# The width-3 depthwise convolution of a ConvFFN: three diagonal matmuls replaced by three vector instructions

## The chip, the cores and the metric

The kernel runs on all 8 cores of one Trainium2 chip. Every core does the same program on its own data: one prompt of 2048 tokens and 16 decode sequences of 8 tokens (128 rows). No core talks to another. The time is the device time in microseconds of the slowest core.

## The reference, cut to what matters

One decoder layer: a norm, an input projection, a gated convolution branch and a window attention branch, a merge, a second norm, and then the ConvFFN that the change touches.

```python
def _causal_conv(u, buf, w):            # width 3, per channel
    full = jnp.concatenate([buf, u], axis=1)
    y = full[:, 0:t] * w[0]
    for tap in range(1, 3):
        y = y + full[:, tap:tap + t] * w[tap]
    return y, full[:, t:]

h2 = _rmsnorm(x, norm2_g) * (1.0 + sc2) + sh2
a, val = jnp.split(h2 @ w_up, 2, axis=-1)          # 1024 -> 2 x 2816
ac, new_ffn = _causal_conv(a, ffn_buf, ffn_conv_w)
x = x + g2 * ((gelu(ac) * val) @ w_down)           # 2816 -> 1024
```

## The kernel before, in words

Activations lie transposed: channels on the 128 partitions, tokens along the free dimension. The 2176 tokens of a core go through in three chunks. Chunks 0 and 1 hold 768 prompt tokens in two groups of 512 and 256 tokens. Chunk 2 holds a group of 512 prompt tokens and one of 128 decode tokens (kind "s"). All stages of a layer run for one chunk before the next chunk starts.

The ConvFFN up stage (the loop over `jf` from L892) makes the 2816 channels in 22 blocks of 128. A block loads 512 KB of weights through a ring of three buffers (`ring_load`, issued by POOL), and then treats its two token groups one after the other:

- PE: 8 matmuls for `a` into PSUM bank `bA` and 8 for `val` into `bV` (both L396).
- ACT: L912 copies `bA` as bf16 into `uext` (for decode tokens L918 into `aes`), which has two columns of history in front. L902 or, in chunk 0, the memset L904 sets this history on DVE, and L942 saves it for the next chunk. In chunk 2 DVE also copies a few columns out of PSUM (L915, L920) for the state outputs.
- PE: three matmuls with a diagonal 128x128 weight and `uext` shifted by one column each time (L931), which add up in a third bank `bU`. DVE makes the three diagonals per block from the identity (L897).
- ACT: L935 takes Gelu of `bU` into `ge`. DVE: L937 multiplies `bV` by `ge` into `AR`.

After the 22 blocks the down projection (L1004) runs 22 matmuls per group and output block over `AR`. In chunk 2, transposes of the saved state (L950) come between the two on PE.

Each engine executes its instructions strictly in the order in which `P.op` lists them, and `Prog` puts a semaphore wait in front of an instruction whose input or buffer another instruction still holds. Only PE skips such waits on itself: a DVE instruction that reads what the DVE instruction before it wrote waits for that one's semaphore. `alloc` hands out the 8 PSUM banks in turn.

Of the kernel before, what the change touches and what calls it, by code (L numbers as in the profile page):

```python
# [8 lines left out]
AF = mybir.ActivationFunctionType  # L9
ALU = mybir.AluOpType  # L10
# [4 lines left out]
NJF = 22  # L15
# [119 lines left out]
def build_nc():  # L135
# [41 lines left out]
    with ExitStack() as st:  # L177
# [73 lines left out]
        def alloc():  # L251
            b = state["bank"]
            state["bank"] = (b + 1) % 8
            return b
# [6 lines left out]
        def PS(b):  # L261
            return "ps%d" % b
# [215 lines left out]
        for ci, ch in enumerate(CHUNKS):  # L478
# [413 lines left out]
            for jf in range(NJF):  # L892
                r_ = ring_load(wup_t[jf], 2048)
                wv_ = ring[r_][:, 0:2048].rearrange("p (k t n) -> p k t n", k=8, t=2)
                ds_ = jf % 2
                for tap in range(3):
                    P.op("dve", lambda e, ds_=ds_, tap=tap, jf=jf: e.tensor_scalar(  # L897
                        out=dgc[ds_][:, tap, :], in0=ident_b[:], scalar1=vecB[:, tap * NJF + jf:tap * NJF + jf + 1], scalar2=None,
                        op0=ALU.mult), r=["ident_b", "vecB"], w=["dgc%d" % ds_])
                us = jf % 2  # L900
# [4 lines left out]
                for gi, (g0, n, kind) in enumerate(groups):  # L905
# [11 lines left out]
                    else:  # L917
# [4 lines left out]
                            r=[PS(bA)], w=["fst:%d" % jf])  # L922
                    bU = alloc()
                    for tap in range(3):
                        if kind == "p":
                            rhs = uext[us][:, g0 + tap:g0 + tap + n]
                            rk = [ukey, "uh%d" % us] + (["u:%d:%d" % (us, gi - 1)] if gi > 0 else [])
                        else:
                            rhs = aes[:, jf, :, tap:tap + 8]
                            rk = [ukey, "aes_h"]  # L930
                        P.op("pe", lambda e, ds_=ds_, tap=tap, rhs=rhs, bU=bU, n=n: e.matmul(  # L931
                            ps[:, bU, 0:n], lhsT=dgc[ds_][:, tap, :], rhs=rhs, start=(tap == 0), stop=(tap == 2)),
                            r=["dgc%d" % ds_] + rk, w=[PS(bU)])
                    gs_ = (jf * 2 + gi) % 2
                    P.op("act", lambda e, gs_=gs_, n=n, bU=bU: e.activation(out=ge[gs_][:, 0:n], in_=ps[:, bU, 0:n], func=AF.Gelu),  # L935
                         r=[PS(bU)], w=["ge%d" % gs_])
                    P.op("dve", lambda e, gs_=gs_, jf=jf, g0=g0, n=n, bV=bV: e.tensor_tensor(  # L937
# [193 lines left out]
```

How the kernel before makes its waits and increments, by code:

```python
            def body(eng, ops=ops, e=e):  # L111
                seen = {}
                for o in ops:
                    need = {}
                    for x in o.deps:
                        s = gsem[x.dma] if x.dma is not None else sems[x.eng]
                        key = id(s)
                        if x.count > seen.get(key, 0):
                            if key not in need or need[key][1] < x.count:
                                need[key] = (s, x.count)
                    for key, (s, cnt) in need.items():
                        eng.wait_ge(s, cnt)
                        seen[key] = cnt
                    ins = o.fn(eng)
                    if o.dma is not None:
                        ins.then_inc(gsem[o.dma], 16)
                    elif o.signal:
                        ins.then_inc(sems[e], 1)
                if e == "sp":
                    for g, lst in self.dma_groups.items():
                        eng.wait_ge(gsem[g], 16 * len(lst))
```

## Time and profile before

| what | value |
|---|---|
| runs of the kernel before | 1745.21, 1748.38 and 1930.48 us, median 1748.38 us |
| profiled execution | 1745.56 us; its span on the slowest core is 1744.0 us (1.6 us lie around it) |
| spans of the eight cores | 1729.2 to 1744.0 us |
| granted PE clock, mean by core | 0.903 to 0.919 of full speed |
| PE, DVE, ACT busy, share of the span | 81%, 31%, 29% |

The spans of the cores lie within one per cent, so one core, the slowest, stands for all. Shares of busy time are means over very different stages; what a change in the up stage is worth has to be read inside that stage. Its three passes lie at about 406 to 540 us, 943 to 1077 us and 1540 to 1666 us.

### The profile page before, as it was taken

The page shows a single profiled execution, that of the slowest core. Times are in us where ns is not written, and L with a number is a line of the kernel's source. Part 1 is how long each engine was busy: PE and PEld are TensorE (multiplying, and loading weights), DVE is VectorE, ACT ScalarE, POOL GpSimd, SP SyncE. Part 2 cuts the span into 40 slices and gives each one's busy share as a digit, 9 for nine tenths or more (in the row PEclk, how much of TensorE's full clock was granted, in tenths as well). Part 3 has the DMA queues.
Part 4 walks back from the last instruction along what each step waited for, and adds up shares of the span by engine and source line. Part 5 has one row for each costly group of instructions (what it writes and reads, how often), then busy time and mean ns, then how long its engine had stood idle before and what let it go on. Part 6 is the DMA issues. An engine that isn't in the chain of part 4 may idle for free.

```text
span 1744.0 us, 28423 instructions; the slowest of 8 cores (1729.2 to 1744.0 us)
## 1 busy us (share of the span) xinstructions
PE 1417.1 (81%) x10666; PEld 852.3 (49%) x10666; DVE 542.2 (31%) x1370; ACT 511.7 (29%) x831; POOL 115.4 (7%) x208
## 2 busy tenths in 40 slices
PE   0488888788999858988996999955429899779996
PEld 0345555454655445555554665632218555445553
DVE  0224442143332222454234332123101443443322
ACT  0333441134331143444115332043121442322212
POOL 0000000000000000000000000001040000000000
PEclk9999999898999968999998999976756999979997
DMA  8724358852556641434543556641861456425571
GB/s 152 147 53 73 56 96 134 151 93 49 85 85 108 110 145 30 74 55 73 100 82 49 86 85 101 111 138 14 138 58 38 75 99 122 76 49 97 91 131 67
DMA packets 50439, 156.05 MB, mean 89 GB/s; under 512 B 20952, under 2 KB 23896, under 8 KB 43552
## 3 DMA queue, kind: packets, MB, share of 16 engines
q0 software_dynamic: 43584, 130.59, 45.3%
q1 hardware_dynamic: 6720, 23.63, 4.3%
q8 instruction: 88, 1.44, 0.3%
q14 instruction: 47, 0.39, 0.1%
HBM read 274.83 MB, written 13.89 MB: 166 GB/s over the span
## 4 chain that ended last, share of the span: by engine, by line
PE 71%; DMA 10%; ACT 9%; DVE 5%; issue 4%; POOL 0%; DVEq 0%; ACTq 0%; SPq 0%; POOLq 0%
PE ps L396 46%; PE ps L1004 9%; PE ps L931 4%; DMA ring<-wmg_t 3%; DMA kcd<-ck 2%; ACT hT L338 2%; PE ps L630 2%; PE ps L346 2%; ACT pT L600 2%; ACT hT L364 2%; DMA xl<-xin 1%; PE ps L713 1%; DVE tmp L360 1%; DVE pT L603 1%; PE ps L984 1%
## 5 line engine op out<-in xcount | busy, mean ns | idle before, releaser
L396 PE MATMUL ps<-hT,ring 128*128 128x512 bf16 (+2 forms) x4608 | 788.3, 325 | 26.5 <-DMA ring<-wmg_t 16.6
L396 PEld LDWEIGHTS ps<-hT,ring 128*128 128x128 bf16 x4608 | 422.0, 100 | 339.5 <-issue 66.5
L396 PE MATMUL ps<-arena,ring 128*128 128x512 bf16 (+2 forms) x1152 | 185.3, 317 | 0.0
L1004 PE MATMUL ps<-arena,ring 128*128 128x512 bf16 (+2 forms) x1056 | 162.7, 317 | 0.0
L937 DVE TENSOR_TENSOR arena<-ps,ge 128x512 bf16<-128x512 f32 (+2 forms) x132 | 70.8, 536 | 236.7 <-ACT ge L935 166.3
L396 PEld LDWEIGHTS ps<-arena,ring 128*128 128x128 bf16 x1152 | 105.2, 98 | 73.3 <-issue 0.6
L1004 PEld LDWEIGHTS ps<-arena,ring 128*128 128x128 bf16 x1056 | 96.0, 98 | 66.3
L935 ACT ACTIVATE ge<-ps 128x512 bf16<-128x512 f32 (+2 forms) x132 | 62.4, 473 | 169.4 <-PE ps L931 164.0
L346 PE MATMUL ps<-hT,ones_b 128*128 128x512 bf16 (+2 forms) x144 | 37.4, 425 | 86.4 <-ACT hT L338 86.4
L338 ACT ACTIVATE hT<-xT 128x4096 bf16<-128x4096 f32 (+2 forms) x18 | 46.8, 2614 | 202.1 <-DVE xT L384 199.6
L384 DVE SCALAR_TENSOR_TENSOR xT<-ps,modT,xT 128x512 f32<-128x512 f32 (+1 forms) x80 | 50.9, 643 | 154.8 <-PE ps L1004 128.9
L931 PE MATMUL ps<-uext,dgc 128*128 128x512 bf16 x330 | 76.2, 340 | 10.3 <-ACT uext L912 5.7
L912 ACT ACTIVATE uext<-ps 128x512 bf16<-128x512 f32 x110 | 56.4, 512 | 95.4 <-PE ps L396 95.4
L600 ACT ACTIVATE pT<-ps 128x1024 bf16<-128x1024 f32 (+1 forms) x68 | 64.1, 943 | 48.4 <-PE ps L593 46.1
L360 DVE TENSOR_TENSOR tmp<-xT,rstd 128x512 f32<-128x512 f32 (+2 forms) x96 | 50.2, 535 | 82.8 <-ACT rstd L351 70.0
L865 DVE TENSOR_TENSOR t<-ps,sga 128x512 bf16<-128x512 f32 (+2 forms) x48 | 25.7, 536 | 158.8 <-PE ps L396 158.2
L861 ACT ACTIVATE sga<-ps 128x512 bf16<-128x512 f32 (+2 forms) x48 | 22.7, 473 | 172.9 <-PE ps L396 172.8
L346 PEld LDWEIGHTS ps<-hT,ones_b 128*128 128x128 bf16 x144 | 15.8, 122 | 103.9 <-issue 99.2
L267 POOL DMA_DIRECT2D ring<-wup_t x66 | 34.9, 528 | 462.0 <-PE ps L931 255.5
L630 PE MATMUL ps<-pT,vsb 128*64 128x128 bf16 x496 | 34.0, 224 | 38.5 <-DVE pT L603 38.5
L364 ACT ACTIVATE hT<-tmp,modT 128x512 bf16<-128x512 f32 (+1 forms) x80 | 54.6, 723 | 13.3 <-DVE tmp L360 11.7
L603 DVE TENSOR_TENSOR pT<-pT,Dp_sb 128x1024 bf16<-128x1024 bf16 (+1 forms) x68 | 43.9, 645 | 43.5 <-ACT pT L600 41.9
(140 smaller groups left out, 1122.5 us busy)
## 6 DMA issues: line engine op xcount, KB each, us to landing
ring<-wup_t POOLq DMA_DIRECT2D x66, 512.0 KB, 5.5
ring<-wmg_t POOLq DMA_DIRECT2D x24, 1024.0 KB, 9.2
ring<-wcv_t POOLq DMA_DIRECT2D x24, 768.0 KB, 7.5
ring<-wdn_t POOLq DMA_DIRECT2D x24, 704.0 KB, 6.7
ring<-wada_t POOLq DMA_DIRECT2D x12, 1024.0 KB, 10.5
xl<-xin SPq DMA_DIRECT2D x17, 512.0 KB, 4.0
y<-xs SPq DMA_DIRECT2D x17, 512.0 KB
ring<-wq_t POOLq DMA_DIRECT2D x6, 1024.0 KB, 8.3
```

The source lines that it names most:

```text
L338: P.op("act", lambda e, g0=g0, n=n: e.activation(out=hT[:, :, g0:g0 + n], in_=xT[:, :, g0:g0 + n], func=AF.Square), r=xk_, w=hk_)
L346: P.op("pe", lambda e, kc=kc, g0=g0, n=n, b=b: e.matmul(ps[:, b, 0:n], lhsT=ones_b[:], rhs=hT[:, kc, g0:g0 + n], start=(kc == 0), stop=(kc ...
L360: P.op("dve", lambda e, kc=kc, g0=g0, n=n, tb=tb: e.tensor_tensor(out=tmp[tb][:, 0:n], in0=xT[:, kc, g0:g0 + n], in1=rstd[:, 0:n], op=ALU. ...
L364: P.op("act", lambda e, kc=kc, g0=g0, n=n, tb=tb: e.activation(out=hT[:, kc, g0:g0 + n], in_=tmp[tb][:, 0:n], func=AF.Identity, scale=modT ...
L396: P.op("pe", lambda e, kc=kc, l_=l_, r2_=r2_, b=b, n=n: e.matmul(ps[:, b, 0:n], lhsT=l_, rhs=r2_, start=(kc == 0), stop=(kc == 7)), r=[wke ...
L600: P.op("act", lambda e, sp_=sp_, lo=lo, hi=hi, pslot=pslot: e.activation(out=pT[pslot][:, lo:hi], in_=ps[:, 2 * sp_:2 * sp_ + 2, :].rearra ...
L603: P.op("dve", lambda e, lo=lo, hi=hi, pslot=pslot, hk=hk: e.tensor_tensor(out=pT[pslot][:, lo:hi], in0=pT[pslot][:, lo:hi], in1=Dp[:, hk * ...
L630: P.op("pe", lambda e, dst=dst, half=half, lc=lc, lhs=lhs, pslot=pslot, c0_=c0_, ki=ki, lastk=lastk: e.matmul(dst[half * 64:(half + 1) * 6 ...
L931: P.op("pe", lambda e, ds_=ds_, tap=tap, rhs=rhs, bU=bU, n=n: e.matmul(ps[:, bU, 0:n], lhsT=dgc[ds_][:, tap, :], rhs=rhs, start=(tap == 0) ...
L935: P.op("act", lambda e, gs_=gs_, n=n, bU=bU: e.activation(out=ge[gs_][:, 0:n], in_=ps[:, bU, 0:n], func=AF.Gelu), r=[PS(bU)], w=["ge%d" % ...
L937: P.op("dve", lambda e, gs_=gs_, jf=jf, g0=g0, n=n, bV=bV: e.tensor_tensor(out=AR[:, jf, g0:g0 + n], in0=ps[:, bV, 0:n], in1=ge[gs_][:, 0: ...
L1004: P.op("pe", lambda e, kc=kc, g0=g0, n=n, b=b, ld_=ld_: e.matmul(ps[:, b, 0:n], lhsT=ld_, rhs=AR[:, kc, g0:g0 + n], start=(kc == 0), stop= ...
```

## The change

The diagonals and the three matmuls go. DVE computes the three taps from the same `uext` or `aes` columns: a multiplication by the first weight (TENSOR_SCALAR, bf16 to f32, into `C_sb`), then two multiply-and-add instructions (SCALAR_TENSOR_TENSOR, the first f32 in place in `C_sb`, the second from `C_sb` to bf16 in `B_sb`). ACT's Gelu then reads `B_sb` in SBUF in place of a PSUM bank. A group uses two PSUM banks in place of three.

```diff
-                ds_ = jf % 2
-                for tap in range(3):
-                    P.op("dve", lambda e, ds_=ds_, tap=tap, jf=jf: e.tensor_scalar(
-                        out=dgc[ds_][:, tap, :], in0=ident_b[:], scalar1=vecB[:, tap * NJF + jf:tap * NJF + jf + 1], scalar2=None,
-                        op0=ALU.mult), r=["ident_b", "vecB"], w=["dgc%d" % ds_])
...
-                    bU = alloc()
-                    for tap in range(3):
...
-                        P.op("pe", lambda e, ds_=ds_, tap=tap, rhs=rhs, bU=bU, n=n: e.matmul(
-                            ps[:, bU, 0:n], lhsT=dgc[ds_][:, tap, :], rhs=rhs, start=(tap == 0), stop=(tap == 2)),
-                            r=["dgc%d" % ds_] + rk, w=[PS(bU)])
                     gs_ = (jf * 2 + gi) % 2
-                    P.op("act", lambda e, gs_=gs_, n=n, bU=bU: e.activation(out=ge[gs_][:, 0:n], in_=ps[:, bU, 0:n], func=AF.Gelu),
-                         r=[PS(bU)], w=["ge%d" % gs_])
+                    if kind == "p":
+                        taps = [uext[us][:, g0 + tap:g0 + tap + n] for tap in range(3)]
+                        accv, outv = C_sb[gs_][:, 0:n], B_sb[gs_][:, 0:n]
+                        rk = [ukey, "uh%d" % us] + (["u:%d:%d" % (us, gi - 1)] if gi > 0 else [])
+                    else:
+                        taps = [aes[:, jf, :, tap:tap + 8] for tap in range(3)]
+                        accv, outv = sview(C_sb[gs_][:, 0:n]), sview(B_sb[gs_][:, 0:n])
+                        rk = [ukey, "aes_h"]
+                    wcol = [vecB[:, tap * NJF + jf:tap * NJF + jf + 1] for tap in range(3)]
+                    P.op("dve", lambda e, accv=accv, taps=taps, wcol=wcol: e.tensor_scalar(
+                        out=accv, in0=taps[0], scalar1=wcol[0], scalar2=None, op0=ALU.mult),
+                        r=rk + ["vecB"], w=["C_sb%d" % gs_])
+                    P.op("dve", lambda e, accv=accv, taps=taps, wcol=wcol: e.scalar_tensor_tensor(
+                        out=accv, in0=taps[1], scalar=wcol[1], in1=accv, op0=ALU.mult, op1=ALU.add),
+                        r=rk + ["vecB", "C_sb%d" % gs_], w=["C_sb%d" % gs_])
+                    P.op("dve", lambda e, accv=accv, outv=outv, taps=taps, wcol=wcol: e.scalar_tensor_tensor(
+                        out=outv, in0=taps[2], scalar=wcol[2], in1=accv, op0=ALU.mult, op1=ALU.add),
+                        r=rk + ["vecB", "C_sb%d" % gs_], w=["B_sb%d" % gs_])
+                    P.op("act", lambda e, gs_=gs_, n=n: e.activation(out=ge[gs_][:, 0:n], in_=B_sb[gs_][:, 0:n], func=AF.Gelu),
+                         r=["B_sb%d" % gs_], w=["ge%d" % gs_])
                     P.op("dve", lambda e, gs_=gs_, jf=jf, g0=g0, n=n, bV=bV: e.tensor_tensor(
                         out=AR[:, jf, g0:g0 + n], in0=ps[:, bV, 0:n], in1=ge[gs_][:, 0:n], op=ALU.mult),
                         r=[PS(bV), "ge%d" % gs_], w=[ARK(jf, gi)])
```

The same kind of diagonal matmul in the gated convolution branch (L780) stays.

## Rows read from the trace of the kernel before

**Rows 1.** The page, its line of busy time by engine over the span.
```profile
PE 1417.1 (81%) x10666; PEld 852.3 (49%) x10666; DVE 542.2 (31%) x1370; ACT 511.7 (29%) x831; POOL 115.4 (7%) x208
```

**Rows 2.** Windows of two up stages: length, busy PE, PEld, DVE, ACT, POOL, clock, DMA.
```profile
406.00:540.00 134.00, 133.95 (x819) 80.86 (x820) 39.84 (x148) 43.31 (x87) 11.10 (x21) 0.99 0.52 86
...
1540.00:1662.00 122.00, 115.00 (x808) 63.64 (x809) 43.76 (x178) 35.82 (x86) 11.09 (x21) 0.97 0.53 92
```

**Rows 3.** Chain that ended last, chunk 0, pieces nineteen blocks apart: start, length.
```profile
416.78 3.45 PE ps L396 x16
...
534.14 3.45 PE ps L396 x16
```

**Rows 4.** Timeline of one block, chunk 0: start, length, engine, [idle before <-releaser].
```profile
491.55 0.43 DVE L937 TENSOR_TENSOR arena<-ps,ge 128x256 bf16<-128x256 f32 x1 [1.24 <-ACT ge L935]
491.89 0.16 DVE L942 COPY ahalo<-uext 128x2 bf16<-128x2 bf16 x1
491.96 0.97 DVE L897 TENSOR_SCALAR dgc<-ident_b,vecB 128x128 bf16<-128x128 bf16 x3
...
492.88 0.06 DVE L904 MEMSET uext<- 128x2 bf16 x1
...
495.10 0.60 ACT L935 ACTIVATE ge<-ps 128x512 bf16<-128x512 f32 x1 [1.78 <-PE ps L931]
495.80 0.69 DVE L937 TENSOR_TENSOR arena<-ps,ge 128x512 bf16<-128x512 f32 x1 [2.86 <-ACT ge L935]
```

**Rows 5.** DVE groups by line and shape: count | busy, mean ns | idle before.
```profile
L897 DVE TENSOR_SCALAR dgc<-ident_b,vecB 128x128 bf16<-128x128 bf16 x198 | 49.9, 252 | 14.4 <-DVE dgc L897 0.4
L937 DVE TENSOR_TENSOR arena<-ps,ge 128x512 bf16<-128x512 f32 x66 | 45.7, 692 | 179.4 <-ACT ge L935 109.0 <-PE ps L396 62.0 <-ACT aes L918 8.3
L937 DVE TENSOR_TENSOR arena<-ps,ge 128x256 bf16<-128x256 f32 x44 | 18.7, 425 | 51.0 <-ACT ge L935 51.0
...
L972 DVE SCALAR_TENSOR_TENSOR xT<-xT,vecA,rstd 128x512 f32<-128x512 f32 x24 | 16.2, 744 | 22.5 <-ACT rstd L351 22.5
...
L902 DVE COPY uext<-ahalo 128x2 bf16<-128x2 bf16 x44 | 7.3, 165 | 0.0
...
L972 DVE SCALAR_TENSOR_TENSOR xT<-xT,vecA,rstd 128x256 f32<-128x256 f32 x16 | 6.5, 479 | 16.8 <-ACT rstd L351 16.8
...
L434 DVE TENSOR_SCALAR modT<-modT 128x256 f32<-128x256 f32 x2 | 0.6, 294 | 0.2
...
L286 DVE CAST ident_b<-ident_f 128x128 bf16<-128x128 f32 x1 | 0.2, 227 | 3.2 <-DMA ident_f<-ident 3.2
```

**Rows 6.** ACT groups by line and shape that read SBUF: the same columns.
```profile
L351 ACT ACTIVATE rstd<-rs 128x512 f32<-128x512 f32 x9 | 5.7, 630 | 1.1 <-ACT rs L349 0.4
...
L351 ACT ACTIVATE rstd<-rs 128x256 f32<-128x256 f32 x6 | 2.5, 416 | 0.6
```

**Rows 7.** Timeline at both ends of the three up stages.
```profile
405.33 0.58 ACT L912 ACTIVATE uext<-ps 128x512 bf16<-128x512 f32 x1
...
406.94 1.28 ACT L935 ACT_TABLE_LOAD   x1 [1.03 <-PE ps L931]
...
540.15 6.11 PE L1004 MATMUL ps<-arena,ring 128*128 128x512 bf16 x33
...
943.05 0.58 ACT L912 ACTIVATE uext<-ps 128x512 bf16<-128x512 f32 x1
...
1077.12 2.10 PE L1004 MATMUL ps<-arena,ring 128*128 128x512 bf16 x9
...
1541.54 0.97 DVE L897 TENSOR_SCALAR dgc<-ident_b,vecB 128x128 bf16<-128x128 bf16 x3
...
1665.86 6.36 PE L1004 MATMUL ps<-arena,ring 128*128 128x512 bf16 x45
```

**Rows 8.** Windows of 4 us in chunk 0's attention stage, the columns of rows 2.
```profile
148.00:152.00 4.00, 4.00 (x18) 1.72 (x17) 1.47 (x6) 1.15 (x3) 0.53 (x1) 0.58 0.18 19
...
172.00:176.00 4.00, 1.97 (x22) 1.53 (x19) 2.23 (x5) 2.45 (x4) 0.00 (x0) 1.00 0.00 0
```

More of the change, by code:

```diff
@@ L922, in build_nc @@
                             r=[PS(bA)], w=["fst:%d" % jf])
-                    bU = alloc()
-                    for tap in range(3):
[L925 to L930, printed above, removed]
-                        P.op("pe", lambda e, ds_=ds_, tap=tap, rhs=rhs, bU=bU, n=n: e.matmul(
-                            ps[:, bU, 0:n], lhsT=dgc[ds_][:, tap, :], rhs=rhs, start=(tap == 0), stop=(tap == 2)),
-                            r=["dgc%d" % ds_] + rk, w=[PS(bU)])
```

## The prediction, made before the changed kernel ran

> **What bounds the kernel now.** I read the page's line of busy time first [rows 1]: PE 81%, DVE 31%, ACT 29%. That invites the thought that DVE has room for three more instructions per group. The windows of the up stage come next [rows 2]: in chunk 0 PE is busy for 133.95 of 134 us at a granted clock of 0.99, while DVE works 39.84 us and ACT 43.31 us. So PE alone bounds this stage. The chain that ended last gives its pace [rows 3]: two pieces 19 blocks apart start at 416.78 and 534.14, thus 117.36 / 19 = 6.18 us a block. A block has 19 matmuls per group, 3 of them taps; without these PE would need 16/19 of 6.18, or 5.20 us. That is the offer: 0.98 us a block, some 21.5 us in chunk 0, as much in chunk 1, and 3/19 of about 120 us, 19 us, in chunk 2; 62 us in all, if nothing else comes late.
>
> The timeline of one block then shows how the work is chained [rows 4]. DVE multiplies (L937) only when ACT's Gelu is done: the Gelu of 512 columns starts at 495.10, takes 0.60 and the multiply starts at 495.80, 0.10 after its end. Before, this chain hung beside PE and nobody waited for it. In the changed code it is a loop of its own: DVE makes three taps, then its next instruction in order is the multiply, which waits for Gelu, which waits for the third tap. The taps of the next group stand behind the multiply in DVE's queue. So DVE idles for every Gelu, and the sum that matters is not DVE's busy time but the round trip.
>
> **The new chain, part by part.** The prices of a handover: the three L897 depend on one another and take 0.97 us for 3 x 0.252 [rows 4, 5], so a dependent DVE instruction starts (0.97 - 0.756) / 2 = 0.107 us after the end of the one before it. ACT to DVE was 0.10. I take 0.11 for every handover, also from DVE to ACT. Independent DVE instructions overlap instead: L937 of 256 columns takes 0.425, yet L942 starts 0.34 after it, and L942 (0.16) is followed after 0.07 [rows 4, 5].
>
> The Trainium skill speaks against this price (VectorE: DVE Perf Modes, section "The DRAIN you can't avoid"): it has eight vector copies take the same time with a semaphore after each as with one after the last, so that a dependence costs nothing. By that rule each DVE-to-DVE handover would fall from +0.11 to the overlap of -0.085; the trace disagrees, with 0.36 from start to start for an L897 that waits, against 0.07 for a 0.16 us copy followed by one that does not. The rule is a rival below.
>
> The two multiply-and-adds: L972 is the same instruction, all in SBUF: 0.744 at 512 columns, 0.479 at 256 [rows 5], so about 1.035 ns a column and 0.347 at 128. One operand is now bf16; I take no gain from that.
>
> The first tap (bf16 in, f32 out, scalar from a column) has no row. Bounds: at L972's slope, 0.746 and 0.48; at half of that slope, with a fixed 0.213 (L972's 0.744 less 512 x 1.035 ns), 0.48 and 0.346 (0.28 at 128). L434, one f32 tensor and a scalar, takes 0.294 for 256, and L286, which changes the type, 0.227 for 128; L937, two operands, needs 0.425 for 256 [rows 5]. Single operands from SBUF go at the half slope, mixed types too, so I take the low end.
>
> Gelu now reads SBUF: L351, an ACT instruction on SBUF, takes 0.630 and 0.416 [rows 6], against 0.60 out of PSUM [rows 4]; 0.31 at 128 by the same slope.
>
> Group of 512: 0.48 + 0.11 + 0.744 + 0.11 + 0.744 + 0.11 + 0.63 + 0.11 = 3.04 until the multiply starts; the next DVE instruction follows 0.61 later (0.692 less the overlap): 3.645. Group of 256: 0.346 + 0.11 + 0.479 + 0.11 + 0.479 + 0.11 + 0.416 + 0.11 + 0.34 = 2.50. Between blocks: L942 0.07, then L902 0.165 + 0.11 [rows 5], as the first tap reads what it writes; in chunk 0 the memset's 0.06 in its place [rows 4]. ACT's copy into `uext` for the next group runs behind the Gelu in the shadow of the multiply and these copies, so it costs nothing in chunks 0 and 1; uncovered it would cost up to 0.6. Block: **6.385 us in chunk 0, 6.49 in chunk 1**, both above the old 6.18. In chunk 2: 3.645 + 0.11 (L920) for the 512; for the 128, 1.61 to the end of Gelu; then the short multiply (0.29 by the slope) no longer covers the `uext` copy: 0.50 more for it, 0.11, and L915's start 0.08: 2.30. Block: 6.055.
>
> What goes away: the taps and the weight loads on PE, and L897, 3 x 0.36 us of DVE work, which lay in DVE's idle time. What moves: weight loads of the ring are issued by POOL when PE frees a buffer, now earlier; their landing was hidden and stays so. PE, with two banks a group, can run four groups ahead and then waits for `bV`, which the multiply frees. Its matmuls are late for nobody.
>
> **The ends of the stage.** The down projection can begin before the last block is done: its first 21 matmuls need blocks 0 to 20 only. Chunk 0 [rows 7]: `uext` is ready at 405.91, the first tap starts at 406.02, the first Gelu adds a table load of 1.28, which PE's work used to cover. After 21 x 6.385 and 3.04 + 0.69 for the last 512 group plus a handover the 22nd matmul may start at 545.23. Before, L1004 began at 540.15 and its 22nd was due 21 x 0.2156 = 4.53 later [rows 3, 7], at 544.68. So +0.55. Chunk 1 [rows 7]: 943.63 + 0.11 + 1.28 + 21 x 6.49 + 3.84 = 1085.15 against 1077.12 + 4.53: +3.5. Chunk 2 [rows 7]: the first tap starts when L897 no longer stands ahead of it, 1541.54 + 0.28. PE must first do the transposes of L950, and these need L920 of the last block, behind the 21st round: 1541.82 + 1.28 + 21 x 6.055 + 3.85 = 1674.1, then 0.8 of transposes; or, if their banks are those of the last group, its multiply at about 1676 and up to 2.4 of transposes. L1004 starts between 1674.9 and 1678.5, against 1665.86: I take the middle, +10.8.
>
> PE then stands still for 4 to 8 us ahead of the 22nd matmul (in chunk 2 ahead of the transposes). Such a pause costs clock: after one of 2.5 us the granted clock was 0.58 over 4 us of solid work, elsewhere a stretch with PE busy for 1.97 of 4 us kept 1.00 [rows 8]. That bounds it at 0 and 0.42 x 4 = 1.7 us; I take 1.7 for each chunk, since these pauses are longer.
>
> **Sum:** 0.55 + 3.5 + 10.8 + 3 x 1.7 = 20 us. Against the profiled execution's 1745.56 that is **1765 us**, 1.1% slower. The undisturbed runs lie at 1745.2 and 1748.4, so this execution stands for them, at their lower end.
>
> **Rivals.**
> - *PE stays the bound and the kernel gets faster.* The place is DVE's wait for Gelu. Without it (0.11 + 0.63 + 0.11 and 0.636, each plus the overlap) a block of chunk 1 would take 6.49 - 1.66 = 4.83 us, under PE's 5.20, and the 62 us would come in full: 1684 us. It decides as soon as the round trip is under 6.18. The share of DVE [rows 1] speaks for it, the order of DVE's queue against it. A weaker form is the rule on dependences above: five handovers a block less 0.195 each (four in chunk 2) give 5.41, 5.51 and 5.275, hence 58 us off my sum: 1707 us. Together 5%.
> - *The first tap runs at the full slope.* Plus 0.40 a block in chunks 0 and 1 and 0.33 in chunk 2, 24.5 us: 1790 us. 14%. L434 and L286 speak against it.
> - *Handovers cost more,* since one instruction now carries two or three waits. At 0.17 each, nine a block, 0.54 us more over 64 blocks: 35 us, 1800 us. 8%.
> - *PE's clock falls.* PE now pauses about 0.6 us in every group. It decides from a mean granted clock of 5.20 / 6.4 = 0.81 downward; at 0.75 a block takes 6.93, some 30 us more: 1795 us. The attention stage, where PE rests in pauses like these, kept 1.00 [rows 8]. 5%.
>
> The Trainium skill has this last one as a rule (TensorE: Matmul & The Clock Gate, section "A second HAM failure mode: psum-queue depth-cycling"): a PE that idles briefly between groups while its PSUM banks cycle swings between the two clock levels. The 1.00 in rows 8 does not bear it out for pauses of this size.
>
> **How the numbers follow.** My forecast has 68%, the rivals 5, 14, 8 and 5. Unknowns inside the forecast (no clock loss, -5; handovers at 0.10, -6; the transposes at either end, 2 each way; 0.02 more a handover, +11) put it at 1752 to 1779. With the slow first tap and a margin at both ends for what no row shows, the range is 1746 to 1794; the rest, some 18%, lies beyond. Two per cent, 1710.6 and 1780.5, is about what a measurement of this kernel can tell from no change. Faster: 0.05. Slower takes the slow tap, the dear handovers, the clock, less the cases in which these come only in part: 0.22. Within: 0.73.
>
> **What will show it.** In the profile after, DVE in the up stage should be busy about 73% (4.72 of 6.49 us) and stand before L937 waiting for Gelu, some 0.6 to 0.85 us in every group; the chain of waits should name DVE and ACT there, PE no more; blocks of 6.4, 6.5 and 6.05 us; the first tap at 0.48; PE busy for about 0.8 of the stage, its pauses ended by L937, at a clock near 1. A block near 5.2 us would prove the round trip wrong, one at 6.8 the first tap or the handovers; a clock below 0.8 the fourth rival.

## The result and the profile after

The changed kernel takes 1776.82 us (median of 9 runs), the kernel before 1748.39 (median of 10 on the same chip). Some runs of most versions are several per cent slower, with a lower granted clock on one half of the chip; medians here and below are of all runs, ratios of the others alone. The ratio is **1.017, 95% interval 1.0137 to 1.0202**: slower by 1.7%, about 29.7 us. The forecast was 1765 us, 20 us more than before. The profiled execution of the changed kernel took 1778.19 us, 32.6 more than that of before. Lines move with the change: L928 is the first tap, L931 and L934 are the multiply-and-adds, L937 is now Gelu, L939 the multiply (before L937), L907 the copy into `uext`, L897 or L899 the history, L944 its saving, L910 and L915 the state copies of chunk 2, L952 the transposes and L1006 the down projection.

The page, its line of busy time, and the chain that ended last by engine, first after and then before:
```profile
PE 1381.5 (78%) x10270; PEld 821.0 (46%) x10270; DVE 702.5 (40%) x1568; ACT 504.7 (28%) x831; POOL 115.5 (7%) x208
...
PE 53%; DVE 17%; ACT 11%; DMA 10%; issue 7%; DVEq 1%; ACTq 0%; POOL 0%; SPq 0%; POOLq 0%
...
PE 71%; DMA 10%; ACT 9%; DVE 5%; issue 4%; POOL 0%; DVEq 0%; ACTq 0%; SPq 0%; POOLq 0%
```
PE lost 396 matmuls and 35.6 us of work against [rows 1], yet the span grew. DVE, which rose only from 31% to 40%, now holds 17% of the chain in place of 5%. What it stands for shows in the waits (engine, what waited for whom: us in total, times, longest):
```profile
ACT ge L937 <- DVE B_sb L934: 302.0, 129, 3.1
...
DVE arena L939 <- ACT ge L937: 77.3, 97, 2.1
...
PE ps L396 <- DVE arena L939: 36.5, 31, 1.4
```
Gelu waits for the third tap, the multiply for Gelu, and PE for the multiply. The windows of the three up stages, with the columns of [rows 2]:
```profile
412.00:555.00 143.00, 123.56 (x703) 69.50 (x702) 94.67 (x213) 40.73 (x89) 11.71 (x22) 0.95 0.51 86
...
956.00:1100.00 144.00, 117.77 (x702) 67.21 (x702) 96.77 (x214) 40.59 (x88) 11.63 (x22) 0.99 0.50 85
1560.00:1699.00 139.00, 98.95 (x696) 53.31 (x694) 90.51 (x239) 37.19 (x90) 11.63 (x22) 0.96 0.50 88
```
No engine is full. PE, which worked without a break in chunk 0 [rows 2], is busy 86%, 82% and 71%; DVE 66%, 67% and 65%. If no engine is full, the stage must be bound by waits, and a loop of them is the candidate. The timeline of one block of chunk 0 shows it (start, length, engine, [idle before <-releaser]); it stands against [rows 4]:
```profile
479.00 0.42 DVE L939 TENSOR_TENSOR arena<-ps,ge 128x256 bf16<-128x256 f32 x1 [0.61 <-PE ps L396]
479.34 0.16 DVE L944 COPY ahalo<-uext 128x2 bf16<-128x2 bf16 x1
479.44 0.06 DVE L899 MEMSET uext<- 128x2 bf16 x1
479.70 0.49 DVE L928 TENSOR_SCALAR C_sb<-uext,vecB 128x512 f32<-128x512 bf16 x1 [0.20 <-DVE uext L899]
480.29 0.75 DVE L931 SCALAR_TENSOR_TENSOR C_sb<-uext,vecB,C_sb 128x512 f32<-128x512 bf16 x1
481.15 0.75 DVE L934 SCALAR_TENSOR_TENSOR B_sb<-uext,vecB,C_sb 128x512 bf16<-128x512 bf16 x1
...
482.05 0.63 ACT L937 ACTIVATE ge<-B_sb 128x512 bf16<-128x512 bf16 x1 [2.66 <-DVE B_sb L934]
...
482.85 0.69 DVE L939 TENSOR_TENSOR arena<-ps,ge 128x512 bf16<-128x512 f32 x1 [0.95 <-ACT ge L937]
483.46 0.34 DVE L928 TENSOR_SCALAR C_sb<-uext,vecB 128x256 f32<-128x256 bf16 x1
...
483.69 5.36 PE L396 MATMUL ps<-hT,ring 128*128 128x512 bf16 x32 [1.23 <-DVE arena L939]
```
From 479.70 on the work walks in single file: tap, tap, tap on DVE, Gelu on ACT while DVE idles 0.95 us, multiply on DVE, and only then the taps of the next group. PE stands 1.23 us, gets its bank back from the multiply, and does the 32 matmuls of a whole block in one go.

The first and the last multiply of 512 columns of a chunk give the pace; for chunk 0 they are:
```profile
417.13 0.69 DVE L939 TENSOR_TENSOR arena<-ps,ge 128x512 bf16<-128x512 f32 x1 [2.10 <-ACT ge L937]
...
555.00 0.69 DVE L939 TENSOR_TENSOR arena<-ps,ge 128x512 bf16<-128x512 f32 x1 [0.95 <-ACT ge L937]
```
They are 21 blocks apart: 137.87 / 21 = **6.565 us** a block, where it was 6.18 [rows 3]. In chunk 1 the same two instructions start at 960.88 and 1099.40, **6.596** a block, in chunk 2 at 1563.46 and 1692.22, **6.131**.

The groups by line and shape (count | busy, mean ns | idle before), against [rows 5, 6]:
```profile
L931 DVE SCALAR_TENSOR_TENSOR C_sb<-uext,vecB,C_sb 128x512 f32<-128x512 bf16 x66 | 49.6, 752 | 6.9
...
L937 ACT ACTIVATE ge<-B_sb 128x512 bf16<-128x512 bf16 x66 | 41.5, 629 | 165.9 <-DVE B_sb L934 165.9
...
L928 DVE TENSOR_SCALAR C_sb<-uext,vecB 128x512 f32<-128x512 bf16 x66 | 32.1, 486 | 10.1 <-DVE uext L899 3.2 <-DVE uext L897 3.2 <-ACT uext L907 2.5
...
L934 DVE SCALAR_TENSOR_TENSOR B_sb<-uext,vecB,C_sb 128x256 bf16<-128x256 bf16 x44 | 21.3, 484 | 4.6
```
Each instruction costs within 2% of what the prediction took for it. The price of the work is not what went wrong.

The ends of the stages, against [rows 7]:
```profile
412.15 0.58 ACT L907 ACTIVATE uext<-ps 128x512 bf16<-128x512 f32 x1
...
555.84 5.71 PE L1006 MATMUL ps<-arena,ring 128*128 128x512 bf16 x24 [4.87 <-DVE arena L939]
...
1100.24 4.00 PE L1006 MATMUL ps<-arena,ring 128*128 128x512 bf16 x17 [5.03 <-DVE arena L939]
...
1695.18 4.02 PE L952 MATMUL ps<-ident_f,fst 128*34 128x128 f32 x22 [11.68 <-DVE arena L939]
...
1699.80 1.45 PE L1006 MATMUL ps<-arena,ring 128*128 128x512 bf16 x6 [0.60 <-ACT xs L957]
```
The down projection does 21 matmuls from 546.27 on and then stands 4.87 us for the 22nd, until the multiply of the last block is done; in chunk 1 it is 5.03. In chunk 2 the transposes stand 11.68 us, for the multiply of the last group. And PE comes back slow: the 22 transposes run at a granted clock of 0.62. The window from the 22nd matmul of chunk 0 to the next norm, columns of [rows 2]:
```profile
555.84:610.00 54.16, 54.16 (x320) 32.42 (x321) 10.96 (x20) 0.42 (x1) 3.70 (x7) 0.95 0.56 99
```
The same 320 matmuls took 51.32 us at a granted clock of 1.00 before (544.68 to 596.00).

**Where the 32.6 us went.** On the slowest core, from the first `uext` copy to the next norm (ACT, L338, at 596.06 and 1133.03 before, 610.00 and 1153.58 after): chunk 0 596.06 - 405.33 = 190.73 before and 610.00 - 412.15 = 197.85 after, +7.1; chunk 1 (943.05 and 955.83 to those) 189.98 and 197.75, +7.8. Chunk 2, from the last L372 of the norm (1541.33 before, 1558.61 after) to the next norm (1713.56 before, 1747.49 after): 172.23 and 188.88, +16.7. Together 31.6 of 32.6 us: the loss lies in the three up stages and their ends. The stretches between them differ as well (the first stage begins 6.8 us later, the other three stretches are 1.2 to 3.3 us shorter), but in sum by 1 us only.

### The profile page after: what moved, and what is told of

Same layout as the page of the kernel before. It is cut to its first block, busy times and chain, and to the rows that moved or that the text cites. A ratio compares the mean times of both kernels' runs of the same rounds, so it can differ in the third digit from the quotient of the medians.

```text
span 1776.7 us, 28064 instructions; the slowest of 8 cores (1757.0 to 1776.7 us)
## 1 busy us (share of the span) xinstructions
PE 1381.5 (78%) x10270; PEld 821.0 (46%) x10270; DVE 702.5 (40%) x1568; ACT 504.7 (28%) x831; POOL 115.5 (7%) x208
## 4 chain that ended last, share of the span: by engine, by line
PE 53%; DVE 17%; ACT 11%; DMA 10%; issue 7%; DVEq 1%; ACTq 0%; POOL 0%; SPq 0%; POOLq 0%
PE ps L396 33%; PE ps L1006 9%; DVE C_sb L931 4%; DVE B_sb L934 4%; ACT ge L937 3%; DMA ring<-wmg_t 3%; DVE C_sb L928 2%; DMA kcd<-ck 2%; PE ps L630 2%; DVE arena L939 2%; PE ps L346 2%; ACT pT L600 2%; ACT hT L338 2%; ACT hT L364 2%; DVE tmp L360 2%
## 5 line engine op out<-in xcount | busy, mean ns | idle before, releaser
L396 PE MATMUL ps<-arena,ring 128*128 128x512 bf16 (+2 forms) x1152 | 195.7, 329 | 0.0
L1006 PE MATMUL ps<-arena,ring 128*128 128x512 bf16 (+2 forms) x1056 | 167.8, 323 | 10.5 <-DVE arena L939 9.9
L937 ACT ACTIVATE ge<-B_sb 128x512 bf16<-128x512 bf16 (+2 forms) x132 | 66.6, 505 | 302.0 <-DVE B_sb L934 302.0
L396 PEld LDWEIGHTS ps<-arena,ring 128*128 128x128 bf16 x1152 | 108.4, 101 | 80.0 <-issue 22.5
L1006 PEld LDWEIGHTS ps<-arena,ring 128*128 128x128 bf16 x1056 | 97.8, 100 | 80.2 <-issue 12.7
L939 DVE TENSOR_TENSOR arena<-ps,ge 128x512 bf16<-128x512 f32 (+2 forms) x132 | 70.7, 536 | 102.6 <-ACT ge L937 77.3
L338 ACT ACTIVATE hT<-xT 128x4096 bf16<-128x4096 f32 (+2 forms) x18 | 46.8, 2614 | 205.1 <-DVE xT L384 202.2
L931 DVE SCALAR_TENSOR_TENSOR C_sb<-uext,vecB,C_sb 128x512 f32<-128x512 bf16 x110 | 70.9, 645 | 11.5
L934 DVE SCALAR_TENSOR_TENSOR B_sb<-uext,vecB,C_sb 128x512 bf16<-128x512 bf16 x110 | 70.9, 644 | 11.5
```

The costliest lines, as they stand in the source:

```text
L338: P.op("act", lambda e, g0=g0, n=n: e.activation(out=hT[:, :, g0:g0 + n], in_=xT[:, :, g0:g0 + n], func=AF.Square), r=xk_, w=hk_)
L396: P.op("pe", lambda e, kc=kc, l_=l_, r2_=r2_, b=b, n=n: e.matmul(ps[:, b, 0:n], lhsT=l_, rhs=r2_, start=(kc == 0), stop=(kc == 7)), r=[wke ...
L931: P.op("dve", lambda e, accv=accv, taps=taps, wcol=wcol: e.scalar_tensor_tensor(out=accv, in0=taps[1], scalar=wcol[1], in1=accv, op0=ALU.m ...
L934: P.op("dve", lambda e, accv=accv, outv=outv, taps=taps, wcol=wcol: e.scalar_tensor_tensor(out=outv, in0=taps[2], scalar=wcol[2], in1=accv ...
L937: P.op("act", lambda e, gs_=gs_, n=n: e.activation(out=ge[gs_][:, 0:n], in_=B_sb[gs_][:, 0:n], func=AF.Gelu), r=["B_sb%d" % gs_], w=["ge%d ...
L1006: P.op("pe", lambda e, kc=kc, g0=g0, n=n, b=b, ld_=ld_: e.matmul(ps[:, b, 0:n], lhsT=ld_, rhs=AR[:, kc, g0:g0 + n], start=(kc == 0), stop= ...
```

## The experiments

The theory is that of the prediction: DVE's queue in order makes taps, Gelu and multiply a loop, and the loop is the bound. Its rivals: DVE is too slow for the work in itself; single prices are off (a dependence costs nothing, an extra instruction only its own time); PE or its clock sets the pace. "Stage" means below the time from the first Gelu's table load to the next norm, mean over eight cores: 188.58, 188.26 and 169.50 us before, 194.07, 194.71 and 186.38 in the changed kernel. All ratios are to the kernel before.

To move single steps the loop over blocks and groups was cut into functions: `up_A` holds the matmuls, ACT's copy into `uext` or `aes` and the state copies, `up_B` the history, the three taps and Gelu, `up_C` the multiply, `up_H` the saving of the history. The changed kernel is A, B, C, H for every group. One thing more changes by the cut, in chunk 2 alone: the history now stands behind the first state copy in DVE's queue, where it stood ahead of it. Experiment 8 gives its price, some 5 us; experiments 1 to 3 have the same order and can carry as much in chunk 2. The diffs of experiments 1 and 2 are against this loop.

**1. The multiply one group later** (`late_multiply`).
```diff
             for k, u in enumerate(units):
                 up_A(*u)
                 up_B(*u)
-                up_C(*u)
+                if k > 0:
+                    up_C(*units[k - 1])
                 up_H(*u)
+            up_C(*units[-1])
```


> The changed kernel with the multiply of a group (L939) put one group later in the vector engine's queue: it now comes after the three taps of the next group. The order of the other engines stays, so the scalar engine still copies the next group's uext only after the Gelu of this group. Theory (the round trip vector - scalar - vector bounds the stage): the wait for Gelu is no longer ahead of the multiply, but the next first tap waits for Gelu plus the uext copy, so a block costs 3.27 + 2.69 = 5.96 us in chunks 0 and 1 in place of 6.57, and 5.6 in place of 6.12 in chunk 2; the time falls from 1777 to about 1739. Rival 1 (the vector engine's work itself, not its waiting, bounds the stage): no change, 1777. Rival 2 (the tensor engine or its clock bounds the stage): no change, 1777.


Measured: 1756.13 us, ratio 1.0059 (1.0024 to 1.0095). It gained 21 us on the changed kernel, not the whole 38. Stages: 184.77, 185.35 and 184.14, so chunk 2 hardly moved. Timelines, a narrow tap of chunk 0 and then the step from a group of 512 to the one of 128 in chunk 2:
```profile
474.15 0.35 DVE L940 TENSOR_SCALAR C_sb<-uext,vecB 128x256 f32<-128x256 bf16 x1 [0.82 <-ACT uext L909]
...
1600.84 0.63 ACT L949 ACTIVATE ge<-B_sb 128x512 bf16<-128x512 bf16 x1 [2.86 <-DVE B_sb L946]
...
1601.38 0.26 ACT L915 ACTIVATE aes<-ps 128x128 bf16<-128x128 f32 x1
1601.81 0.19 DVE L917 COPY fst<-ps 128x32 f32<-128x32 f32 x1 [0.92 <-PE ps L396]
1601.91 0.28 DVE L940 TENSOR_SCALAR C_sb<-aes,vecB 128x128 f32<-128x128 bf16 x1
```
The multiply no longer waits, but the first tap still does: ACT's copy (L909 into `uext`, L915 into `aes`) stands behind the Gelu of the group before. The loop is shorter by the multiply, and it is still a loop through ACT. In chunk 2 the state copies (L917, L912 there) stand in DVE's queue as well, ahead of the taps, and start only behind ACT's copy of the same bank: L917 comes 0.17 us after the end of L915, although its line names PE, whose values ACT had read before. The 512-column tap of chunk 0 starts at 470.79 and 476.84, a block of 6.05 where 5.96 was expected.

**2. The copies one group earlier** (`early_copy`): order A of the next group, B, C, H.
```diff
             for k, u in enumerate(units):
-                up_A(*u)
+                if k == 0:
+                    up_A(*u)
+                if k + 1 < len(units):
+                    up_A(*units[k + 1])
                 up_B(*u)
                 up_C(*u)
                 up_H(*u)
```


> The changed kernel with the matmuls and the uext copy of group g+1 put ahead of the taps and the Gelu of group g in program order, and the multiply left where it was. Theory: the vector engine still stands before its multiply until Gelu is done, so a block stays at 6.57 us in chunks 0 and 1; only chunk 2, where the uext copy was not covered by the short multiply, gains about 0.2 us a block: 1772 to 1777. Rival (the copies on the scalar engine come too late and bound the stage): the time falls by 20 us or more.


Measured: 1779.8 us, ratio 1.0175 (1.0104 to 1.0246); stages 193.17, 194.02 and 186.18. In chunks 0 and 1 nothing to speak of, as expected: in the changed kernel the copy lies in the shadow of the multiply. The 0.2 us a block expected of chunk 2 did not come (186.18 against 186.38); the changed order of history and state copy weighs against it there, so this run does not show what the copy costs in chunk 2.

**3. Both moves** (`both`): A of the next group, B, C of the group before, H.


> Both reorderings at once: uext copy of group g+1 ahead of the Gelu of group g, multiply of group g-1 behind the taps of group g. Nothing is left out. Theory: the vector engine never waits for Gelu; its own work is about 4.95 us a block in chunks 0 and 1, less than the tensor engine's 5.20, so the tensor engine bounds the stage again and the full offer of 62 us against the kernel before comes in, less a few us at the ends: 1690, range 1683 to 1705. Rival 1 (the vector engine's work bounds it): a block stays near 6.5 us, 1770 or more. Rival 2 (tensor clock falls when it pauses): a granted clock below 0.9 in the stage and 1720 or more.


Measured: 1715.16 us, ratio 0.9811 (0.9712 to 0.9909), where 1690 was expected. The window of 100 us in chunk 0, columns of [rows 2]:
```profile
420.00:520.00 100.00, 100.00 (x615) 60.08 (x614) 81.84 (x194) 36.60 (x76) 10.09 (x19) 1.00 0.63 108
```
PE is busy all the time at a granted clock of 1.00 (2.4 GHz), and a block takes 5.20 us (ACT's copy of 512 columns starts at 476.19 and 481.39): PE's own 16/19 of the old 6.18. DVE does the same instructions as in the changed kernel, 82% busy, and nobody waits for it. So DVE is fast enough, and the rivals of DVE's speed and of PE's clock fall here. Stages: 163.54, 163.32, but 182.93 in chunk 2, where the block is still 5.94 (wide taps start at 1567.75 and 1573.69). Its timeline names what is late:
```profile
1570.04 0.63 ACT L949 ACTIVATE ge<-B_sb 128x512 bf16<-128x512 bf16 x1 [2.83 <-DVE B_sb L946]
...
1570.57 0.58 ACT L909 ACTIVATE uext<-ps 128x512 bf16<-128x512 f32 x1
1571.26 0.16 DVE L912 COPY fst<-ps 128x2 f32<-128x2 f32 x1 [1.11 <-ACT uext L909]
1571.33 0.28 DVE L940 TENSOR_SCALAR C_sb<-aes,vecB 128x128 f32<-128x128 bf16 x1
```
`up_A` contains the state copy L912 of two columns. Drawn forward with the rest, the copy of the next group stands on DVE ahead of the taps of this one, and it starts only after ACT's copy of the same bank, which stands behind Gelu. A 0.16 us instruction closes the loop again.

**4. The state copies behind their own taps** (`both_fst`), else as 3.
```diff
             def up_A(jf, gi):
...
-                    if last and gi == len(groups) - 2:
-                        P.op("dve", lambda e, n=n, bA=bA, jf=jf: e.tensor_copy(out=fst[:, jf, 32:34], in_=ps[:, bA, n - 2:n]),
...
             def up_B(jf, gi):
...
+                if kind == "p" and last:
+                    P.op("dve", lambda e, n=n, bA=bA, jf=jf: e.tensor_copy(out=fst[:, jf, 32:34], in_=ps[:, bA, n - 2:n]),
```
Only the first of the two state copies is printed; the other moves with it.

> Both reorderings, and the small copies out of PSUM for the state outputs (chunk 2 only) moved from ahead of the taps of the group before to behind the taps of their own group. Nothing is left out. Theory: in the run with both reorderings chunk 2 kept 6.0 us a block because the copy of group g+1 stands in the vector engine's queue ahead of the taps of group g and waits for the scalar engine's uext copy, which waits for Gelu; with the copies moved, the vector engine's own work in chunk 2 is about 4.5 us a block and the tensor engine bounds it at 4.6, some 32 us less: 1683, range 1675 to 1695. Rival (chunk 2 is bound by something else, such as the 128-column groups or the banks): 1705 or more.


Measured: **1687.11 us, ratio 0.9657 (0.9632 to 0.9681)**, as expected; stages 163.32, 163.95 and 151.15. Chunk 2, its timeline:
```profile
1572.51 0.15 DVE L948 COPY fst<-ps 128x2 f32<-128x2 f32 x1
1572.58 0.28 DVE L966 TENSOR_TENSOR arena<-ps,ge 128x128 bf16<-128x128 f32 x1
1572.69 0.63 ACT L944 ACTIVATE ge<-B_sb 128x512 bf16<-128x512 bf16 x1 [2.62 <-DVE fst L948]
1572.78 0.28 DVE L935 TENSOR_SCALAR C_sb<-aes,vecB 128x128 f32<-128x128 bf16 x1
```
DVE no longer idles ahead of the tap at 1572.78. From one L948 to the next (1577.03) it is 4.52 us in place of 5.94; up to 5 of the 32 us that chunk 2 gains are the history's, which no longer stands behind a state copy. This version is faster than both kernels: the move of the taps to DVE is worth 3.4%, once DVE's queue is put in the right order.

**5. No convolution at all** (`no_taps`).
```diff
-                        taps = [uext[us][:, g0 + tap:g0 + tap + n] for tap in range(3)]
...
-                    P.op("dve", lambda e, accv=accv, taps=taps, wcol=wcol: e.tensor_scalar(
...
+                        rv, gv, rk = uext[us][:, 2 + g0:2 + g0 + n], ge[gs_][:, 0:n], [ukey, "uh%d" % us]
...
+                    P.op("act", lambda e, gv=gv, rv=rv: e.activation(out=gv, in_=rv, func=AF.Gelu),
+                         r=rk, w=["ge%d" % gs_])
```


> The changed kernel without any taps: the scalar engine takes Gelu straight from the uext copy, so the convolution is left out. It measures what the tensor engine offers when the diagonal matmuls are gone and nothing replaces them. Theory: a block takes the tensor engine's 5.20 us in chunks 0 and 1 and about 4.65 in chunk 2, 62 us less than the kernel before: 1686, range 1680 to 1695. Rival (the three matmuls cost less than their share because the stage has another bound, such as the weight loads): more than 1705.


Measured: 1669.37 us, ratio 0.9549 (0.9488 to 0.9610), below the 1680 to 1695 expected. Stages 165.69, 165.64 and 146.39: 68.6 us less than before, against 62 by the working of the prediction. Without taps the first Gelu of a stage also comes sooner. Taken from the last write of the norm's output `hT` to the next norm, mean over eight cores, the three stages fall from 553.6 to 480.5 us, by 73.1 of the 77.2 us by which the mean span falls. The other 4.1 us lie outside the stages and stay unexplained (1183.6 us before, 1179.5 here, 1181.1 to 1184.3 in the other versions). What follows: with PE free of the taps the stage runs at PE's pace (busy for 100.00 us from 420 to 520 at a granted clock of 1.00). Taken in the same way, chunks 0 and 1 last 166.8 and 167.5 us in version 4 and 166.8 both times here: in the right order the taps on DVE cost less than 1 us there. In chunk 2 it is 153.9 against 146.8. There a block of version 4 takes 4.52 us, in which DVE waits for no other engine, against 4.35 here (ACT's wide copies start at 1565.64 and 1569.99); so in chunk 2 DVE's own work sets the pace of version 4.

**6. Taps of the wide groups on PE, of the narrow ones on DVE** (`split`).
```diff
+                ds_ = jf % 2
+                for tap in range(3):
+                    P.op("dve", lambda e, ds_=ds_, tap=tap, jf=jf: e.tensor_scalar(
+                        out=dgc[ds_][:, tap, :], in0=ident_b[:], scalar1=vecB[:, tap * NJF + jf:tap * NJF + jf + 1], scalar2=None,
...
-                    if kind == "p":
+                    if gi == 0:
+                        bU = alloc()
...
+                            P.op("pe", lambda e, ds_=ds_, tap=tap, rhs=rhs, bU=bU, n=n: e.matmul(
```


> The changed kernel with the taps of the wide groups (512 columns) back on the tensor engine as diagonal matmuls, and only those of the narrow groups (256, in chunk 2 128) on the vector engine. Nothing is left out. Theory: one Gelu a block still lies in the vector engine's queue behind taps, but the round trip of a narrow group is only about 2.6 us and the vector engine has some 1.2 us to spare in a block, so the tensor engine bounds it with 16 + 3 wide and 16 narrow matmuls: 5.85 us a block in chunks 0 and 1, 5.3 in chunk 2, 19 us less than the kernel before: 1727, range 1718 to 1738. Rival (any tap on the vector engine ahead of its multiply makes the round trip the bound): a block stays at 6.2 us or more, 1745 or more.


Measured: 1757.14 us, ratio 1.0071 (1.0056 to 1.0085). A miss by 30 us: half of the taps back on PE should have ended the loop, and did not. Stages 187.81, 188.89 and 180.25; the blocks from the second on take 6.15, 6.21 and 5.63 us, where 5.85 and 5.3 were expected. Timeline, chunk 0:
```profile
474.02 0.42 DVE L954 TENSOR_TENSOR arena<-ps,ge 128x256 bf16<-128x256 f32 x1 [0.67 <-ACT ge L952]
...
474.43 0.97 DVE L897 TENSOR_SCALAR dgc<-ident_b,vecB 128x128 bf16<-128x128 bf16 x3
475.34 0.06 DVE L904 MEMSET uext<- 128x2 bf16 x1
475.65 0.34 PEld L928 LDWEIGHTS ps<-uext,dgc 128*128 128x128 bf16 x3 [0.58 <-issue]
475.68 0.81 PE L928 MATMUL ps<-uext,dgc 128*128 128x512 bf16 x3
```
The narrow multiply waits for its Gelu, and behind it on DVE stand the diagonals and the history of the next block, which PE's taps need: PE waits for them, Gelu for PE, DVE for Gelu. The 0.58 us are the idle time of the weight loads; PE itself loses about 0.3 us a block, by which its taps come later than in experiment 7. One block earlier, at 469.55, the trace names what they waited for, the memset L904. The loop goes through all three engines: 6.14 us for this block (475.68 to 481.82). I had counted DVE's free time and not its order, the same mistake that the change itself makes.

The loop is about 21 of the 30 us, 21 blocks of 0.30, 0.36 and 0.33 more. The rest is at the end of chunk 2: from the first transpose to the down projection it takes 9.36 us (1662.24 to 1671.60) in place of 2.40 (1663.46 to 1665.86). PE stands 5.66 us of these for ACT's third copy of transposed state, which waits 4.25 us for a DMA to empty its buffer. From there to the next norm it takes 50.43 us in place of 47.70. By the code, a block that takes five PSUM banks in place of six leaves `alloc` at another bank, and the projection's first bank is then one that this copy still holds; no run tested that.

**7. The same with the diagonals issued earlier** (`split_ahead`): the three diagonals and the history go into a function that is called for the next block between the narrow Gelu and the narrow multiply. (The expectation says eight diagonals; a block has three.)
```diff
+            def diag_hist(jf):
...
                         P.op("act", lambda e, gs_=gs_, n=n: e.activation(out=ge[gs_][:, 0:n], in_=B_sb[gs_][:, 0:n], func=AF.Gelu),
                              r=["B_sb%d" % gs_], w=["ge%d" % gs_])
+                        if jf + 1 < NJF:
+                            diag_hist(jf + 1)
                     P.op("dve", lambda e, gs_=gs_, jf=jf, g0=g0, n=n, bV=bV: e.tensor_tensor(
```


> As the split version (taps of the wide groups on PE, of the narrow ones on DVE), but the eight diagonals and the history of the next block are issued in DVE's queue right behind the narrow group's taps, so that they run while DVE would wait for the narrow Gelu, ahead of the narrow multiply. Theory: the split version is bound by a loop through PE that is closed by the diagonals and the history standing behind the narrow multiply (about 1.0 us after it, then PE's taps wait). Taken out of the loop, the block of chunks 0 and 1 falls from 6.12 to about PE's own 5.85 and that of chunk 2 from 5.7 to 5.3 to 5.5: 21 x 0.27 twice and 21 x 0.3 once, about 18 us, so 1735 to 1743 us. Rival: any tap on DVE ahead of its own multiply keeps the round trip DVE, ACT, DVE as the bound, wherever the diagonals stand: it stays at 1757 us.


Measured: 1733.09 us, ratio 0.9926 (0.9905 to 0.9948), 24 us less than `split`. Stages 181.27, 181.67 and 168.12. Timeline, chunk 0:
```profile
473.25 0.97 DVE L895 TENSOR_SCALAR dgc<-ident_b,vecB 128x128 bf16<-128x128 bf16 x3
473.48 0.42 ACT L956 ACTIVATE ge<-B_sb 128x256 bf16<-128x256 bf16 x1 [1.85 <-DVE B_sb L953]
...
475.31 0.81 PE L932 MATMUL ps<-uext,dgc 128*128 128x512 bf16 x3
475.96 5.36 PE L396 MATMUL ps<-hT,ring 128*128 128x256 bf16 x32
```
The diagonals fill the wait for Gelu; the next taps on PE start at 481.16, so the block takes 5.85 us, PE's own time, as expected. In chunk 2 it is 5.00 (1599.62 to 1604.62), less than the 5.3 to 5.5 that I gave, and the time lies just under the 1735 to 1743 expected. Its stage there is hardly shorter than before (168.12 against 169.50), since PE again stands 6.09 us ahead of the projection for that copy. The rival, that any tap ahead of its multiply keeps the loop as the bound, falls. The order was the cause, and it costs nothing to change.

**8. One more dependent instruction in the loop** (`extra_op`): a copy of two columns of `B_sb` onto themselves between the third tap and Gelu.
```diff
+                P.op("dve", lambda e, gs_=gs_: e.tensor_copy(out=B_sb[gs_][:, 0:2], in_=B_sb[gs_][:, 0:2]),
+                     r=["B_sb%d" % gs_], w=["B_sb%d" % gs_])
```


> The changed kernel with one more small vector instruction between the third tap and Gelu: a copy of two columns of B_sb onto themselves, which reads what the tap wrote and which Gelu waits for. It changes no value. Theory (every instruction and handover of the round trip is paid in full): 0.16 us for the copy and 0.11 for one more handover, for 132 groups 36 us more than the changed kernel: 1813, range 1806 to 1820. Rival 1 (a dependence between two vector instructions costs nothing, only their work counts): 0.07 us each, 9 us, 1786. Rival 2 (the tensor engine or its clock bounds the stage): no change, 1777.


Measured: 1817.04 us, ratio 1.0418 (1.0403 to 1.0433), 40.2 us over the changed kernel. Stages 206.12, 207.32 and 203.36. In chunks 0 and 1 that is 12.05 and 12.61 us more than in the changed kernel, or 24.66 / 88 = 0.280 us for each copy. In chunk 2 it is 16.98, or 0.386 each, but not all of it is the copy's: with the history behind the state copy the first tap starts 0.35 us after the state copy (1608.64 to 1608.99), in the changed kernel 0.11 (1689.08 to 1689.19). Without the 44 x 0.106 = 4.7 us of this the copies cost 37 us. The copy's group and the timeline:
```profile
L949 DVE COPY B_sb<-B_sb 128x2 bf16<-128x2 bf16 x132 | 22.7, 172 | 14.4 <-DVE B_sb L946 0.9
```
```profile
485.74 0.75 DVE L946 SCALAR_TENSOR_TENSOR B_sb<-uext,vecB,C_sb 128x512 bf16<-128x512 bf16 x1
486.60 0.17 DVE L949 COPY B_sb<-B_sb 128x2 bf16<-128x2 bf16 x1
...
486.86 0.63 ACT L951 ACTIVATE ge<-B_sb 128x512 bf16<-128x512 bf16 x1 [2.81 <-DVE B_sb L949]
```
The copy starts 0.11 us after the end of the tap and takes 0.17; the sum of 0.28 goes into the loop in full, as chunks 0 and 1 show. A stage bound by PE or its clock would have hidden it (1777 expected), and a dependence that costs nothing would have given 1786.

## Why the prediction was right, and which terms were too small

The direction and the mechanism held: experiments 1, 3 and 4 open the loop step by step with the same instructions on the same engines, and the time falls from 1777 to 1756, 1715 and 1687 us; experiment 8 lengthens it and the stages of chunks 0 and 1 grow by the sum of what is added. The measured time lies 12 us over the forecast and within its range. Point by point:

- **The offer.** PE needs 5.20 us a block without the taps: shown by experiment 3, whose block takes 5.20. The 62 us were real; experiment 4 took 3.4%, some 60 us, off the kernel before.
- **Prices of single instructions.** The first tap at 0.48 measured 0.486; the multiply-and-adds at 0.744 and 0.479 measured 0.752 and 0.484; Gelu from SBUF at 0.630 measured 0.629. The choice of the half slope for the first tap, on the strength of L434 and L286 [rows 5], was right, and the rival of the full slope (1790 us) is out.
- **The handovers, 0.11 each, were too small in sum.** This is the first term that was mis-sized, and most of it lies between the blocks. From DVE to DVE it is right: 480.29 - 480.19 = 0.10. Through ACT it varies: in the block shown Gelu starts 0.15 after the tap's end (481.90 to 482.05) and the multiply 0.17 after Gelu's end (482.68 to 482.85); in the next wide group both take 0.10. Over chunk 0 the means are 0.13 and 0.15 ahead of Gelu (wide and narrow groups) and 0.12 ahead of the multiply, for four of them 0.07 more a block than forecast. The first tap starts 0.20 after the memset's end in most blocks, for which the prediction took 0.11, and L944 takes 0.10 to the next start, not 0.07: together 0.12 of chunk 0's 0.18. In chunk 1 the tap starts 0.18 after the history copy in most blocks, 0.07 of the 0.106. Blocks of 6.565, 6.596 and 6.131 against 6.385, 6.49 and 6.055: 21 x (0.18 + 0.106 + 0.076) = 7.6 us.
- **The rival of dearer handovers** had the right direction with 0.54 us a block, and a third of that size came in chunk 0, though mostly from the step between blocks and not from every handover.
- **The clock after the pause, 1.7 us a chunk, was too small in chunks 0 and 1.** The pauses of 4.87 and 5.03 us came as forecast. From the 22nd matmul to the next norm took 54.16 us in chunk 0 (555.84 to 610.00) and 53.34 in chunk 1, against 596.06 - 544.68 = 51.38 before: 2.8 and 2.0 us. The granted clock of 0.95 in that window, against 1.00 before, fits: 5% of 54.16 is 2.7 us; in chunk 1 it is 0.96, and 4% of 53.34 is 2.1. Together it is 1.4 us more than the forecast's 3.4.
- **The end of chunk 2.** The prediction had two cases and took the middle. The late one came: the transposes waited for the multiply of the last group, 1.8 us over the middle. They were slow, 4.02 us for 22 at a granted clock of 0.62, against 2.56 at 1.00 before (from 1663.46 on), and with 0.60 of wait for ACT the projection began 1699.80 - 1695.18 = 4.62 after their start, not the 2.4 allowed for. The clock took 0.38 x 4.02 = 1.5 us of this 2.2, near the 1.7 forecast for it; beyond that 1.7, 0.5 is over. After that the projection lost nothing: 47.69 us to the next norm against 47.70.
- **The sum.** 7.6 for the longer blocks, 1.4 for the clock in chunks 0 and 1, 2.3 for the end of chunk 2: 11.3 of the 11.6 us between 20 and the 31.6 that the stages show. The attribution is read from the timelines of one execution; no run changed the pauses alone.
- **The rival "PE stays the bound"** (1684 us) was wrong for this kernel; experiment 4, at 1687, is what it describes.
- **The rival of the falling clock.** PE pauses once a block, 1.2 us, not in every group as I wrote. The granted clock did not fall for it: on the slowest core it was 1.00 from 461.50 to 546.00, thirteen blocks with such a pause each, and 1.00 from 966 to 1095 in chunk 1. The 0.95 in the window of chunk 0 above comes from its beginning: from 409.50 to 448.50 the clock stood at 0.81 while PE was busy for 38.50 of 39.00 us, ahead of the pauses, and of the eight cores only 0 and 1 show it from the second block on. The Trainium skill (TensorE: Matmul & The Clock Gate, section "A second HAM failure mode: psum-queue depth-cycling") has a clock that swings when PE idles briefly between groups; by these rows it does not at pauses of this size.
- **The rule on dependences.** The Trainium skill (VectorE: DVE Perf Modes, section "The DRAIN you can't avoid") says that a semaphore after each of eight copies costs nothing extra, and explains it by a flush of the pipeline after every DVE instruction. That a dependence then costs only the overlapped start was my reading. By that reading each copy of experiment 8 would have added 0.07 us; each added 0.28 in chunks 0 and 1, and the measurement decides.
- **What was to show it in the profile.** The waits of DVE ahead of the multiply were 0.56 to 0.95 in the blocks read, forecast 0.6 to 0.85; PE was busy 0.82 to 0.86 in chunks 0 and 1 and 0.71 in chunk 2, forecast about 0.8; DVE 0.65 to 0.67, forecast 0.73, as the windows count overlapping instructions once and I did not.

What stays open: why the handover through ACT takes 0.15 to 0.17 in one group and 0.10 in another, why the first tap of a block starts later behind the memset than other taps behind theirs, and the 4 us that `no_taps` gained outside its stages.

## What to carry to other kernels

An engine with much idle time is not an engine with room: when work moves onto it, follow its queue in order and write down the loop, who waits for whom until the next round begins, before adding up busy times. If the loop is longer than the old bound, the remedy is the order of issue: put the next unit's independent work between producing a value and using what another engine makes of it, and look then for the smallest instruction, here a copy of two columns, that still stands in the wrong place. In experiment 3 it took back half of the gain, in experiment 6 three diagonals and a memset took back all of it in chunks 0 and 1.

## What the runs showed of the hardware that was not expected

- A dependent instruction of two columns in a loop costs 0.28 us (experiment 8, chunks 0 and 1), as much as the first tap of 128 columns takes (0.28).
- A tap that reads what a memset of two columns wrote starts 0.20 us after the memset's end in most blocks, 0.13 at the least, while a tap on a tap starts after 0.10.
- A multiplication from bf16 to f32 with a scalar from a column runs at half the slope of the multiply-and-add: 486 against 752 ns at 512 columns, 344 against 485 at 256.
- The transposes after a pause of 11.68 us took 4.02 us at a granted clock of 0.62 for what took 2.56 at 1.00 before, yet pauses of 1.2 us left the granted clock at 1.00 through thirteen blocks.
